# Another order and another pairing of the places into which weight blocks are loaded

### What is the reference?

```python
for layer in range(DEPTH):                       # 2
    h = h + 0.5 * swiglu(rmsnorm(h, ...), w_gu, w_down)       # 1024 -> 2*2816 -> 1024
    hn = rmsnorm(h, mix_norm[layer])
    if layer == 0:
        h = h + rg_lru_block(hn, ...)            # w_in, conv, gates, scan, w_out
    else:
        h = h + swa_sink_attention(hn, k_band, v_band, ...)
    h = h + 0.5 * swiglu(rmsnorm(h, ...), w_gu, w_down)
    if layer == 0:
        k_band, v_band, valid = shared_kv(h, ...)
return rmsnorm(h, final_norm)
```

### What was edited?

Ahead of block 150 the oldest free place is taken by itself, and only the "hg" places are still paired. From block 150 on any place may be paired with its neighbour in memory on either side, along runs of adjacent places, if the two were freed at most 2 blocks apart, 8 from block 206 and 16 from block 230 on. The raw place of a split block counts as freed one block earlier than before in the order. The prefix and early places become one run, and head and third another; the "tail" place is open two blocks later and up to two blocks later. The rest of the diff only reads addresses from the runs.

```diff
-              ... "tail": [(GATE[-1], FFN[0] + 38)]} | {
+              ... "tail": [(GATE[-1] + 2, FFN[0] + 40)]} | {
...
-FIRST_PAIR = FFN[0]
-APART = 2
+FIRST_PAIR, ANY_PAIR = FFN[0], FFN[0] + 54
+APART, ANY_APART = 2, 8
+
+RUNS = {"low": [("prefix", n) for n in range(4)] + [("early", n) for n in range(RAW_EARLY)],
+        "ring": [("slot" + str(slot), n) for n in range(2) for slot in range(RING)],
+        "hg": [("hg", n) for n in range(8)], "act": [("act", n) for n in range(8)],
+        "more": [("more", n) for n in range(3)], "head": [*(("head", n) for n in range(HEADS_KEPT)), ("third", 0)]}
+IN_RUN = {place: (name, n) for name, run in RUNS.items() for n, place in enumerate(run)}
+NEXT = {left: right for run in RUNS.values() for left, right in zip(run, run[1:])}
...
         place = min(free, key=freed.get)
-        left = next((p for p in free if neighbours(p) == place), place)
-        right = neighbours(left)
-        if FIRST_PAIR <= b < N_BLOCKS - 3 and right in free and abs(freed[left] - freed[right]) <= APART:
+        if b < ANY_PAIR:
+            left = next((p for p in free if neighbours(p) == place), place)
+            right, apart = neighbours(left) if place[0] == "hg" else None, APART
+        else:
+            other = min((p for p in free if NEXT.get(p) == place or p == NEXT.get(place)), key=freed.get, default=None)
+            left, right = (other, place) if other and NEXT.get(other) == place else (place, other)
+            apart = 2 * ANY_APART if b >= KV + KV_BLOCKS + FT else ANY_APART if b >= KV else APART
+        if FIRST_PAIR <= b < N_BLOCKS - 3 and right in free and abs(freed[left] - freed[right]) <= apart:
             places += [left, right]
             seconds.append(b + 1)
             freed[left], freed[right] = b, b + 1
         else:
             places.append(place)
-            freed[place] = b
+            freed[place] = b - 1 if b in SPLITS else b
```

More of the change, by code:

```diff
@@ L134 @@
               "head": [(BAND_SPLITS[-1], N_BLOCKS)] * 3, "third": [(GATE[-1], N_BLOCKS)], "late": [(YB[4], FFN[1] + 12)], "norms": [(XB[DT - 1], KV)], "sq": [(YB[6], N_BLOCKS)],
-              "silu": [(GATE[-1], FFN[0] + GU_BLOCKS + 8)], "tail": [(GATE[-1], FFN[0] + 38)]} | {
+              "silu": [(GATE[-1], FFN[0] + GU_BLOCKS + 8)], "tail": [(GATE[-1] + 2, FFN[0] + 40)]} | {
                   "slot" + str(n): [(LAST_IN_SLOT[n], N_BLOCKS)] * 2 for n in range(RING)}
@@ L244, in trunk_program @@
         taken[0] = 0
+        with ExitStack() as part:
+            raw_low = sb("raw_low", [P, 4 + RAW_EARLY, BLK], where=part)
+        taken[0] = 0
         def sem(name):
@@ L249, in trunk_program @@
         h = sb("h", [P, DT, S])
-        raw_early = sb("raw_early", [P, RAW_EARLY, BLK])
+        sb("raw_early", [P, RAW_EARLY, BLK])
+        assert address["raw_low"] == address["h"] and address["raw_early"] == 4 * BLK
         h_band = sb("h_band", [P, DT, BAND])
@@ L296, in trunk_program @@
             sb("before_heads", [P, 27 * BLK], where=part)
-            raw_head = sb("raw_head", [P, HEADS_KEPT, BLK], where=part)
-            raw_third = sb("raw_third", [P, BLK], where=part)
+            raw_head = sb("raw_head", [P, HEADS_KEPT + 1, BLK], where=part)
+            address["raw_third"] = address["raw_head"] + HEADS_KEPT * BLK
             raw_late = sb("raw_late", [P, BLK], where=part)
@@ L324, in trunk_program @@
             y_cols = sb("y_cols", [P, DT - 2, BAND], where=part)
+        raw_runs = {"low": raw_low, "ring": raw_ring, "hg": raw_hg, "act": raw_act, "more": raw_more, "head": raw_head}
         stat = lc[:, 0:7, :].rearrange("p r (a c) -> p a r c", a=2)
@@ L348, in raw @@
             name, n = PLACE[b]
-            if name == "early":
-                return raw_early[:, n, :]
             if name == "norms":
@@ L358, in raw @@
                 return products[:, TAIL_TILE * BAND:FT * BAND]
[L359 to L365, removed]
+            if name == "first":
+                return raw_first[:, n, :]
             if name == "late":
                 return raw_late[:, :]
-            return {"hg": raw_hg, "act": raw_act, "first": raw_first, "more": raw_more, "head": raw_head}[name][:, n, :]
+            run, n = IN_RUN[PLACE[b]]
+            return raw_runs[run][:, n, :]
         def raw_two(b):
[L372 to L379, removed]
+            run, n = IN_RUN[PLACE[b]]
+            return raw_runs[run][:, n:n + 2, :].rearrange("p a s -> p (a s)")
         bank = [ctx.enter_context(nc.psum_tensor(f"bank{n}", [P, S], F32)) for n in range(8)]
```

### What did one profiled run look like?

How to read it: one execution, slowest core, us unless ns; L and a number is a source line. 1 busy time by engine, 2 the same in 40 slices (tenths; PEclk the granted TensorE clock), 3 DMA queues, 4 the chain that set the end, 5 groups by cost and what they waited for, 6 DMA issues and landing times.

```text
span 759.3 us, 8162 instructions; the slowest of 8 cores (756.5 to 759.3 us)
## 1 busy us (share of the span) xinstructions
PE 743.2 (98%) x3218; PEld 510.4 (67%) x3218; DVE 315.3 (42%) x424; ACT 256.7 (34%) x347; POOL 176.0 (23%) x84
## 2 busy tenths in 40 slices
PE   8999999999999999999999999999999999999976
PEld 7888788888888888888887445788643343643423
DVE  4675313343311333433567966988212121411101
ACT  5643223223211332233522994787200000320001
POOL 0154454445343534444323000000001000000000
PEclk9999999999999999999999999999999999999997
DMA  8994433332323221001395999999999999999993
GB/s 256 326 327 149 134 118 88 106 109 85 111 84 107 88 87 52 1 1 55 104 333 202 294 340 331 336 345 333 340 340 340 335 341 337 337 341 338 341 333 106
DMA packets 35941, 165.76 MB, mean 218 GB/s; under 512 B 4928, under 2 KB 5312, under 8 KB 25664
## 3 DMA queue, kind: packets, MB, share of 16 engines
q1 hardware_dynamic: 34944, 164.77, 65.8%
q10 hardware_dynamic: 960, 0.47, 0.2%
HBM read 164.96 MB, written 0.26 MB: 218 GB/s over the span
## 4 chain that ended last, share of the span: by engine, by line
PE 92%; DMA 5%; DVE 2%; ACT 1%; issue 0%; SPq 0%; DVEq 0%
PE bank L1507 17%; PE bank L1506 17%; PE bank L1508 17%; PE bank L1591 9%; PE bank L1616 9%; PE bank L1603 5%; DMA raw_act<-weights_dram 4%; PE bank L1674 4%; PE bank L1642 2%; PE bank L1633 2%; PE bank L1636 2%; PE bank L1712 1%; PE bank L1546 1%; PE bank L1550 1%; PE bank L1554 1%; PE bank L1714 1%
## 5 line engine op out<-in xcount | busy, mean ns | idle before, releaser
L1506 PE MATMUL bank<-hg_hi,w_hi 128*128 128x512 f32 x384 | 149.9, 390 | 0.0
L1508 PE MATMUL bank<-hg_hi,w_lo 128*128 128x512 f32 x384 | 149.4, 389 | 0.0
L1507 PE MATMUL bank<-hg_lo,w_hi 128*128 128x512 f32 x384 | 149.4, 389 | 0.0
L534 POOL TENSOR_TENSOR w_lo<-raw_early,w_hi 128x1024 fp32r<-128x1024 f32 x30 | 74.0, 2467 | 133.5 <-ACT w_hi L695 133.5
L534 POOL TENSOR_TENSOR w_lo<-raw_first,w_hi 128x1024 fp32r<-128x1024 f32 (+1 forms) x30 | 69.8, 2327 | 85.8 <-ACT w_hi L695 85.8
L1506 PEld LDWEIGHTS bank<-hg_hi,w_hi 128*128 128x128 f32 x384 | 72.1, 188 | 15.3 <-issue 0.2
L1507 PEld LDWEIGHTS bank<-hg_lo,w_hi 128*128 128x128 f32 x384 | 72.1, 188 | 15.2 <-issue 0.2
L1508 PEld LDWEIGHTS bank<-hg_hi,w_lo 128*128 128x128 f32 x384 | 72.1, 188 | 14.8
L1060 DVE TENSOR_TENSOR tmp<-bank,norms 128x512 f32<-128x512 f32 x44 | 30.0, 689 | 108.1 <-PE bank L1508 108.1
L1506 PE MATMUL bank<-act_hi,w_hi 128*128 128x512 f32 x176 | 68.6, 390 | 0.4 <-DVE act_lo L1129 0.4
L665 POOL TENSOR_TENSOR rs<-mean_sq,minus_half 128x1 f32<-128x1 f32 x6 | 5.6, 939 | 273.5 <-DVE mean_sq L1335 273.5
(11 more groups left out here) (266 smaller groups left out, 1047.3 us busy)
## 6 DMA issues: line engine op xcount, KB each, us to landing
raw_early<-weights_dram SPq DMA_DIRECT2D x62, 512.0 KB, 12.2
raw_hg<-weights_dram SPq DMA_DIRECT2D x20, 1024.0 KB, 15.3
raw_act<-weights_dram SPq DMA_DIRECT2D x19, 1024.0 KB, 15.6
raw_ring<-weights_dram SPq DMA_DIRECT2D x15, 1024.0 KB, 13.6
raw_first<-weights_dram SPq DMA_DIRECT2D x22, 512.0 KB, 3.9
raw_early<-weights_dram SPq DMA_DIRECT2D x10, 1024.0 KB, 13.7
raw_more<-weights_dram SPq DMA_DIRECT2D x17, 512.0 KB, 6.7
h<-weights_dram SPq DMA_DIRECT2D x8, 1024.0 KB, 15.6
```

What stands on the lines that cost most here:

```text
L534: unit.tensor_tensor(lo[:, cols], raw(b)[:, cols], hi[:, cols].bitcast(F32), ALU.subtract).then_inc(done, 1)
L1506: nc.tensor.matmul(dst, hi, x_hi[:, k, :], start=(k == 0), stop=False)
L1507: nc.tensor.matmul(dst, hi, x_lo[:, k, :], start=False, stop=False)
L1508: mm = nc.tensor.matmul(dst, lo, x_hi[:, k, :], start=False, stop=(k == k_tiles - 1))
```

### How fast was the old version?

| | before |
|---|---|
| median of 3 runs | 761.78 us (760.36 to 762.42) |
| the profiled execution, its own time | 761.24 us |
| span of its slowest core (8 cores: 756.5 to 759.3) | 759.3 us |
| TensorE matmuls busy | 743.2 us (98%) |
| weights and other input read | 164.96 MB, mean 218 GB/s |
| DMA busy share by 40 slices of 19 us | 8994433332323221001395999999999999999993 |
| chain that ended last | PE 92%, DMA 5%, DVE 2%, ACT 1% |

### What was expected?

The prediction took the weight queue as the bound: 5.3 us of idle time filled (4.6 and 0.7), less 1.5, ends 3.8 us earlier at 758.0 us, between 754.8 and 762.2; faster by over 0.3% had 0.66.

### Did it help?

The edit hardly moved the run time (+0.38%).

The changed kernel takes 764.51 us (median; 761.78 us before). The ratio is 1.0038, with a 95% interval of 1.003 to 1.0047: slower by 0.4%, where 0.5% faster was forecast. In some executions of every kernel but one the cores of one half of the chip ran at a lower granted clock and the time was 4 to 15% longer; the medians include these, and the ratios and the means over several executions leave them out.

What follows compares the result with a forecast made beforehand.

Steps and rivals of the forecast that it cites:

- The weight queue, and not TensorE, decides the time.: Where the change acts: the end, behind a 31.27 us DMA step, moves only by bytes put into idle queue stretches.
- The gap near 410 us and how it is filled.: Behind 405 us, 8.5 us of idle queue from paired places; single places send one block near 408, two near 410.
- 5.3 us are filled, I take off 1.5, the end is 3.8 us earlier.: Three blocks fill 4.6 us, earlier hg pairs 0.7; 1.5 off for the queue running dry behind 470 us; end 758.0 us.
- More single loads ahead of block 150 and more pairs behind it are even.: Around block 150: the added single loads before it and added pairs after it cancel, with nothing put into the sum.
- The strongest way to the other side: From block 206 on, pairs left far apart hold the in-order queue, some 6 us idle: 762.8 us; no separate chance given.

### Why was the prediction wrong?

The main cause of the outcome is a term that the prediction did not have: the start. The change lets the place of a split block count as freed one block earlier, and for block 0, the first of the weight stream, that is -1, the value of an unused place. Block 1 then follows block 0 into the same place, though 21 others are empty, and its load waits 7.6 us until block 0 is split; SyncE issues in order, so all loads behind it wait too. It is issued at about 10 us instead of 3. The mean core is 3.8 us late when it leaves the convolution blocks, the last of which is block 75 (418.7 us against 414.9), the latest about 7. This term alone, put into the kernel before, costs 0.36% (765.31 us, where the kernel before took 762.68 us beside it; ratio 1.0025 to 1.0048); the change as a whole costs 0.38%; and the change without it runs as the kernel before (761.66 us beside the same 762.68; ratio 0.9979 to 1.0004). The prediction used the line only for the last convolution block, where it does what was said, and put nothing into its sum for the start.

Step by step:

- **"The weight queue, and not TensorE, decides the time."** True of the end: 31.27 us of DMA stood in the chain before, 31.13 after. The sentence drawn from it, that the end moves only by bytes put into idle stretches, failed. A late TensorE moves the end as well, since the queue waits for places that TensorE frees. That is why the late start was not absorbed: with only the late start put into the kernel before, the mean core was 3.8 us late when it left block 75. By 470 us it had read at 151.8 GB/s, counted from the start, in place of 154.4, which is 1.2 MB less or, as an estimate at the 338 GB/s of what follows, 3.7 us. Its span was 3.1 us longer (761.4 us against 758.3).
- **The gap near 410 us and how it is filled.** Right in mechanism and in time. In the changed kernel with block 0's place counted as before, the block in the raw_more place was issued at 407.5 to 409.0 us (forecast near 408), the two ring blocks at 409.3 to 410.8 (near 410), and the hg pairs at 414.8 to 416.3 (about 415.5). In the 22 us from 408 on the cores moved 242 to 279 GB/s in place of 190 to 207.
- **"5.3 us are filled, I take off 1.5, the end is 3.8 us earlier."** This is the step that was mis-sized, and the late start has no part in that. With block 0's place counted as before the ratio to the kernel before was 0.9991 (0.9979 to 1.0004), a gain of 0.7 us and of 1.6 at most, not 3.8. With the new pairing behind block 150 taken out as well, so that only the filled gap was left, it was 1.0002, and the mean of the eight spans 759.1 us against 758.8: no gain at all. The 22 us from 408 on moved some 1.3 MB more, 3.9 us of the full queue, and the next 40 us gave it back. The next places in order belong to the gate blocks, with which TensorE spends 6.9 us each, and the blocks behind them; a queue that comes 5 us earlier waits there for the same releases. In the 40 us from 430 on it moved 283 to 304 GB/s in place of 321 to 332, so the bytes moved between 408 and 470 us are the same (281.3 and 281.8 GB/s in the mean). The prediction took something off for this only behind 470 us.
- **More single loads ahead of block 150 and more pairs behind it are even.** Even within the noise of the time: with the old pairing put back behind block 150 the ratio was 1.0002, with the new one 0.9991, and the intervals overlap. The mean of the eight spans is finer and puts the new pairing 1.0 us ahead (758.1 us against 759.1). Nor are there many more pairs behind block 150: 64, where the kernel before has 62, while ahead of it 18 have become 4.
- **The strongest way to the other side**, pairs of places left 8 or 16 blocks apart that hold up the queue, did not come about: from 470 to 730 us the share of the DMA engines is 1.00 with either pairing. The time near 765 us had another reason than the one named.

The Trainium skill's advice on the way to look fits the case: it says to find the gaps on the contended engine and to determine which semaphore it waits for and which instruction raises that (Perfetto Trace Analysis, Optimization Strategy). The trace answers with two different releasers. Near 410 us, in the kernel before, the queue waited 12.3 us at once for TensorE to leave the slot of block 75; from 427 us on, in the kernel after, it waited 15.0 us in three waits for the gate blocks' matmuls. With the first gap filled, the second set the pace.

Two things stay open, each read from one profile of a kernel. From the moment that TensorE left block 75 to the end the cores of the changed kernel took 341.2 us in the mean, those of all other kernels 342.8 to 343.9; no run explains this. And with block 0's place counted as before the cores read 336.4 GB/s in the mean from 470 to 730 us, with the old pairing behind block 150 also 335.3, against 338.4 before and 338.3 in the changed kernel, all at a share of 1.00. Over 260 us that is 1.5 and 2.4 us, and it may hide a small gain of the filled gap. The changed kernel has the new pairing too, so the pairing alone does not make it; the cause is not known.

### What carries over to other kernels?

When a plan of buffers is computed from "freed at" numbers, look at the plan's first entries and at ties with the value of "never used": an off-by-one that is harmless in the middle puts the second load behind the first block's compute. Before an idle stretch of a queue is counted as gain, find the next moment at which all buffers are full in both versions; if the consumer's releases set that moment, bytes moved earlier ahead of it bring little or nothing (here no part of 3.9 us that could be measured), while a late consumer still moves the end. And read the spread of the cores: the time is that of the slowest, and a delay of 3.8 us in the mean was 7 us on one core. The mean of the cores over several executions shows differences, here of 1 us, that the slowest core hides.

### What did the runs show of the hardware?

In the changed kernel the load of block 1 was issued at 9.7 to 10.9 us on all cores, in place of 3. By the time that TensorE left block 75, this had cost 0.6 us on two cores and 2.9 to 7.3 on the others. TensorE's wait behind block 0 differed: 0.24 and 1.01 us on the two, 2.1 to 4.8 us on the rest. Behind the short waits four matmuls took 1.2 us and the next ones started 0.91 us apart by fours; behind the long ones the first four took 1.5 to 2.1 us, and the granted clock was 0.54 on core 2 (18.5 to 22 us) and 0.51 on core 7 (18.66 to 25 us), about the lower of its two levels (1.2 GHz). TensorE's row of core 7, which waited longest, in the kernel after (start, length, group, idle before):

```profile
18.66 2.07 PE L1552 MATMUL bank<-hg_hi,w_hi 128*128 128x512 f32 x4 [4.83 <-DVE w_lo L540]
20.53 1.91 PE L1556 MATMUL bank<-hg_lo,w_hi 128*128 128x512 f32 x4
22.24 1.91 PE L1560 MATMUL bank<-hg_hi,w_lo 128*128 128x512 f32 x4
```

So on six cores the wait was paid for a second time in the clock of the work behind it (1.5 us on core 2), and cores with the same program part by several microseconds in their first 25.
